# A bf16 transformer layer on eight cores: the second norm's modulation as eight passes of 128 columns with per-partition factors

**Profiler page.** The page is one execution under the profiler, slowest core; times in us unless marked ns, Lnnn a source line. Parts: engine busy times, 40 slices in busy tenths (PEclk is TensorE's granted clock), DMA queues, the critical chain, the costliest instruction groups (busy, mean ns, idle before and its releaser), DMA issues.

```text
span 1030.0 us, 20024 instructions; the slowest of 8 cores (1020.7 to 1030.0 us)
## 1 busy us (share of the span) xinstructions
PE 880.1 (85%) x6820; PEld 497.8 (48%) x6820; DVE 703.1 (68%) x1092; ACT 536.3 (52%) x861; POOL 358.4 (35%) x399
## 2 busy tenths in 40 slices
PE   0279999898637787587998999999999999999993
PEld 0234444345326676583544555555555555555541
DVE  4345575665465588563897887976866866776786
ACT  1022333424438688584656555555645555555663
POOL 3012023022011112100004655665655655654773
PEclk9999999999867899899998999999999999999997
DMA  8996144143254855903421507015007007000224
GB/s 167 173 207 158 50 111 108 46 112 72 88 96 65 119 68 66 150 4 104 143 82 27 87 2 123 1 26 98 1 1 123 1 1 123 2 1 1 82 82 164
DMA packets 57028, 80.75 MB, mean 78 GB/s; under 512 B 4449, under 2 KB 41569, under 8 KB 56930
## 3 DMA queue, kind: packets, MB, share of 16 engines
q0 software_dynamic: 40512, 41.75, 26.7%
q1 hardware_dynamic: 16418, 37.73, 12.0%
HBM read 99.38 MB, written 8.39 MB: 105 GB/s over the span
## 4 chain that ended last, share of the span: by engine, by line
PE 63%; DVE 12%; DMA 8%; ACT 7%; issue 7%; POOL 1%; DVEq 0%; another core or an unknown queue 0%; ACTq 0%; POOLq 0%; SPq 0%
PE psbig L676 13%; PE psbig L683 13%; PE psbig L697 13%; PE psbig L488 11%; DMA sb_wm<-w_mod 4%; ACT sb_pT L759 4%; DMA sb_wmS<-w_mod 3%; PE psbig L644 3%; PE psbig L571 3%; PE psbig L604 2%; DVE sb_xm L1030 1%; DVE sb_gl L1018 1%; DVE sb_pT L957 1%; DVE sb_xm L992 1%; ACT sb_gl L794 1%
## 5 line engine op out<-in xcount | busy, mean ns | idle before, releaser
L1106 POOL TENSOR_TENSOR sb_vl<-sb_vl,sb_v 128x410 f32<-128x410 f32 (+1 forms) x110 | 120.9, 1099 | 281.2 <-DVE sb_vl L1024 281.2
L697 PE MATMUL psbig<-sb_wdn,sb_hid 128*128 128x512 bf16 x704 | 167.5, 383 | 9.8 <-POOL sb_hid L1113 8.8
L676 PE MATMUL psbig<-sb_h2T,sb_wupg 128*128 128x412 bf16 (+1 forms) x880 | 172.0, 339 | 1.3 <-DVE sb_gl L1021 1.3
L683 PE MATMUL psbig<-sb_h2T,sb_wupv 128*128 128x412 bf16 (+1 forms) x880 | 171.1, 337 | 0.0
L488 PE MATMUL psbig<-sb_hT,sb_win 128*128 128x512 bf16 (+3 forms) x672 | 134.9, 354 | 12.6 <-DVE sb_hT L873 3.6
L759 ACT ACTIVATE sb_pT<-psbig 128x896 bf16<-128x896 f32 (+1 forms) x136 | 117.2, 903 | 52.6 <-PE psbig L604 48.0
L1113 POOL TENSOR_TENSOR sb_hid<-sb_sl,sb_vl 128x410 bf16<-128x410 f32 (+1 forms) x110 | 133.0, 1209 | 23.1 <-POOL sb_vl L1106 22.8
L794 ACT ACTIVATE sb_gl<-psbig,sb_fcb,sb_fcw 128x410 f32<-128x410 f32 (+1 forms) x110 | 75.7, 689 | 101.5 <-PE psbig L676 101.4
L676 PEld LDWEIGHTS psbig<-sb_h2T,sb_wupg 128*128 128x128 bf16 x880 | 86.1, 98 | 76.0 <-issue 3.6
L1030 DVE TENSOR_TENSOR sb_xm<-psbig,sb_xm 128x1024 f32<-128x1024 f32 x96 | 116.0, 1215 | 6.2 <-PE psbig L697 6.1
L683 PEld LDWEIGHTS psbig<-sb_h2T,sb_wupv 128*128 128x128 bf16 x880 | 86.0, 98 | 67.1
(11 more groups left out here) (133 smaller groups left out, 1184.4 us busy)
## 6 DMA issues: line engine op xcount, KB each, us to landing
sb_xt<-x SPq DMA_DIRECT2D x19, 512.0 KB, 5.2
sb_wm<-w_mod POOLq DMA_DIRECT2D x16, 512.0 KB, 7.1
sb_xr<-x SPq DMA_DIRECT2D x16, 512.0 KB, 3.8
out<-sb_xm SPq DMA_DIRECT2D x16, 512.0 KB, 2.6
sb_wupg<-w_up POOLq DMA_DIRECT2D x4, 1024.0 KB, 11.3
sb_wupv<-w_up POOLq DMA_DIRECT2D x4, 1024.0 KB, 15.5
sb_wdn<-w_down POOLq DMA_DIRECT2D x4, 1024.0 KB, 19.7
sb_bst<-btab SPq DMA_DIRECT2D x8, 448.0 KB, 4.7
```

What stands on the lines that cost most here:

```text
L676: mm = T.matmul(PS[bg][:, 0:no + 2], wupg[s][:, kc, i * 128:(i + 1) * 128], h2T[:, kc, o0:o0 + no + 2], start=(kc == 0), stop=(kc == 7))
L683: mm = T.matmul(PS[bg + 1][:, 0:no + 2], wupv[s][:, kc, i * 128:(i + 1) * 128], h2T[:, kc, o0:o0 + no + 2], start=(kc == 0), stop=(kc == 7))
L697: mm = T.matmul(PS[b0 + half][:, :], hid[:, i, t * 128:(t + 1) * 128], wdn[s][:, i, half * 512:(half + 1) * 512], start=(i == 0), stop=(i ...
L1106: G.tensor_tensor(vl[k][:, 0:no], vl[k][:, 0:no], v2[k][:, 0:no], ALU.add).then_inc(g_va, 1)
```

**Old kernel.**

| what | value |
|---|---|
| median of 3 runs (lowest, highest) | 1032.14 us (1031.97, 1033.59) |
| profiled execution: its own time | 1031.02 us |
| its span on the slowest core (core 3; all: 1020.7 to 1030.0) | 1030.0 us |
| TensorE matmul busy | 880.1 us (85%) |
| VectorE busy | 703.1 us (68%) |
| ScalarE busy | 536.3 us (52%) |
| GpSimd busy | 358.4 us (35%) |
| mean granted TensorE clock, core 3 | 0.960 |
| chain that ended last | TensorE 63%, VectorE 12%, DMA 8%, ScalarE 7%, issue 7% |

**Computes.**

```python
h = modulate(rms_norm(x, g_norm1), sh1, sc1)             # modulate(h, shift, scale) = h*(1+scale)+shift
q, k, v, a, g = jnp.split(h @ w_in, SPLITS, axis=-1)
...                                                      # neighbourhood attention y_na, Conformer convolution y_cv
x = x + gt1 * (jnp.concatenate([y_na, y_cv], axis=-1) @ w_out)
h2 = modulate(rms_norm(x, g_norm2), sh2, sc2)            # the modulation that the change touches
x = x + gt2 * conv_ffn(h2, w_up, ffn_w, ffn_b, w_down)   # up, width-3 depthwise conv, silu(gate)*val, down
return rms_norm(x, g_final)
```

**Modification.** Before, VectorE writes a tile of `h2T` in two passes of 1024 columns: a product from PSUM with the factors `A2` broadcast along the tokens, and a sum over the result with `SH2` broadcast likewise, with a wait between them. After, it does so in eight passes of 128 columns; each multiplies one chunk by `A2[:, kc]` and adds `SH2[:, kc]`, both given as one value per partition. The semaphore `v_hm2` that stood between product and sum is gone. TensorE's transposes of tile i, which waited for the product of the tile two before, wait for its finished modulation, and so does the first `down`.

```diff
@@ TensorE, step n2c
-                        q.wait_ge(v_hm2, i - 2)
+                        q.wait_ge(v_h2, i - 2)
@@ TensorE, step down
                     if m < 2:
-                        q.wait_ge(v_hm2, NOWN)
+                        q.wait_ge(v_h2, NOWN)
@@ VectorE, step n2c
                     q.wait_ge(v_A2, 1)
                     q.wait_ge(p_n2, i + 1)
-                    V.tensor_tensor(hv, PS[6 + (i + 1) % 2].bitcast(BF16)[:, 0:1024].rearrange("p (c t) -> p c t", t=128),
-                                    A2[:].unsqueeze(2).broadcast_to([128, 8, 128]), ALU.mult).then_inc(v_hm2, 1)
-                    q.wait_ge(v_hm2, i)
-                    V.tensor_tensor(hv, hv, SH2[:].unsqueeze(2).broadcast_to([128, 8, 128]), ALU.add).then_inc(v_h2, 1)
+                    tps = PS[6 + (i + 1) % 2].bitcast(BF16)
+                    for kc in range(8):
+                        op = V.tensor_scalar(hv[:, kc, :], tps[:, kc * 128:(kc + 1) * 128], A2[:, kc:kc + 1], SH2[:, kc:kc + 1],
+                                             ALU.mult, ALU.add)
+                    op.then_inc(v_h2, 1)
```

More of the change, by code:

```diff
@@ L407, in build @@
             sem("v_" + n) for n in ("w4", "ln", "ws", "qb", "q0", "pb", "rec", "on", "yT")]
-        v_h20, v_xh, v_xm, v_rst2, v_hm2, v_h2, v_ds = [sem("v_" + n) for n in ("h20", "xh", "xm", "rst2", "hm2", "h2", "ds")]
+        v_h20, v_xh, v_xm, v_rst2, v_h2, v_ds = [sem("v_" + n) for n in ("h20", "xh", "xm", "rst2", "h2", "ds")]
         v_g1, v_gl, v_vl, v_dn, v_fin = [sem("v_" + n) for n in ("g1", "gl", "vl", "dn", "fin")]
```

**After the run.** Change in run time: -0.31%.

The changed kernel takes 1028.66 us (median of ten executions) against 1032.87 us for the kernel before, run beside it. The ratio is 0.9969 with a 95% interval of 0.9960 to 0.9978, which is 3.2 us (2.3 to 4.1 us) less. Four of the ten executions before and two of the ten after ran in a slower state of the chip, at 1080 to 1160 us; the medians count them, the ratio and the 3.2 us leave them out.

The account below looks back on a forecast made before the run. VectorE, about 2.06 us late, was taken to set the projection stage's end. Last add 2 us earlier plus 2 us counted from the modulations before the MLP: 1032.1 - 4 = 1028.1 us, range 1025.6 to 1031.7 us.

Parts of the forecast that it names:

- VectorE's lag: End of projection stage: VectorE, behind since the down-weight passes, ends it about 2.06 us late; repaid, last add 2 us earlier.
- The price of a pass: Modulation in the projection stage: a new pass takes 0.29 us, 0.21 us start to start; eight take 1.7 us, 0.75 us less.
- The term of 2 us behind the last add: Between last add and VectorE's first MLP work: four tiles' modulations shrink by up to 3 us, 2 us counted.
- The way to the other side: Projection stage: passes without overlap, 0.36 us each, VectorE 4.1 us a tile against TensorE's 3.9; about 1037 us; slower 0.07.

**Why the prediction was right, and which of its terms was not.**

**The cause: VectorE's lag, right.** The prediction said that VectorE, behind since its three passes over the down weights, sets the end of the projection stage, and that a cheaper modulation repays the lag. With the narrow passes for tiles 3 to 12 alone, the last residual add starts 3.73 us after the last tile's first projection matmul and not 5.68 us, and the stretch from that matmul to the MLP's fifth gate product falls from 25.11 to 23.17 us on every core. Taking the three passes out of the kernel before, with its modulation untouched, does exactly the same. This is the main cause of the measured gain: 1.94 of the 2.44 us that the traces show. The lag was put at 2.06 us, from the matmuls' end; 1.95 us of it could be repaid, since the add starts 0.11 us after that end even when it waits for TensorE.

**The price of a pass, too low but sufficient.** The prediction built a 128-column pass from a small read of PSUM (176 ns), columns at 0.48 ns and 50 ns for two factors: 0.29 us long, 0.21 us from start to start, 0.75 us saved a tile. Measured were 0.34 us and 0.25 us, and adds that followed each other at 3.66 us follow at 3.21 us where VectorE sets the pace: 0.45 us saved a tile. Each pass overlaps the next by 0.09 us, as the older operations did by 0.08 us, so that part held. The prediction counted five tiles behind the weight passes to repay the lag; four modulations stand there. Inside the projection stage neither error touched the time, because the saving began while the weight passes still ran (the lag behind the last of them was 1.45 us and not 2.79 us), and at the last add but one VectorE had caught up. An estimate from these numbers: a pass 0.05 us dearer costs 0.40 us more a tile and would save only 0.05 us of it, so most of the lag would have stayed.

The Trainium skill, VectorE: DVE Perf Modes, "The TRN2 errata", gives 120 cycles and, without a faster mode, one per column for a read from PSUM, which makes 258 ns for 128 columns at 0.96 GHz, an estimate by that page; the measured distance of 251 ns agrees. The same section, on sources in SBUF, warns that many small tiles each pay a fixed latency, and advises at least 512 elements. These passes read PSUM, and they do pay for being small: eight of them take 2.01 us, where the old product did the same 1,024 columns in 1.21 us. The tile is still 0.45 us cheaper, because they spare the second pass of 1.23 us over the result.

**The term of 2 us behind the last add was mis-sized.** The prediction let up to 3 us of VectorE's work vanish between the last add and the MLP, and counted 2 us of it. Four modulations at 0.45 us are 1.8 us, and VectorE's last modulation did end 9.45 us after the last add in place of 11.21 us. Of this the traces give only 0.49 us back, as the mean of eight cores:

- The MLP's fourth unit (a gate and a value product) no longer waits for VectorE, which had put it back by 0.88 us a core before.
- The first gate product comes 1.75 us earlier and not 1.95 us: 0.20 us go to the last tile's transposes, which now wait for a whole modulation and not for its product. The semaphore was in the diff, and the prediction did not price it.
- The first unit of the MLP takes 4.25 us in place of 4.06 us, 0.19 us given back.

So 1.95 - 0.20 + 0.88 - 0.19 = 2.44 us, as measured. With the narrow passes for the last four tiles alone the stretch fell by 0.86 us. What capped the term was TensorE's clock. TensorE waits 3.29 us for the last scaled tiles and is then granted half its clock (0.50), so the first unit takes 4.25 us in the mean against 2.79 us at full clock. Before, that cost was hidden behind VectorE: the first unit took 3.72 to 4.48 us, and the stretch was 25.1 us on all cores. After, it is what binds, and the stretch ranges from 21.76 to 23.33 us. When 14 matmuls that nobody reads kept TensorE busy ahead of that wait, the clock stayed at 1.00 and the stretch was 21.37 us on all cores. That is 3.74 us under the kernel before, 1.95 us for the lag and 1.79 us for the four modulations, nearly the 2 us counted.

**The sum.** The prediction's 4 us against 3.2 us timed (2.3 to 4.1 us) looks like a small error, but its parts were 1.95 us in place of 2.06 us and 0.49 us in place of 2 us. The traces account for 2.44 us. The remaining 0.8 us is within the interval of the timing and is claimed for nothing. That the two medians, 1032.87 and 1028.66 us, lie 4.2 us apart is no support for the 4 us.

**The way to the other side** asked for passes that do not overlap and cost 0.36 us each. A pass does last 0.34 us, close to that, but starts 0.25 us after the one before it. An estimate: eight passes end to end would take 2.72 us and a tile 3.92 us, just over TensorE's 3.90 us. By that estimate the overlap is what let VectorE catch up.

**Left open.** The run with narrow passes for tiles 3 to 12 was timed at 4.0 us (2.4 to 5.7 us) less, which is more than the 1.94 us of its stretch; with one profile of each kernel, and stage starts that differ by some us between executions, the surplus could not be placed.

**What to carry to other kernels.**

When an engine is nearly as busy as the one that paces a stage, look for what put it behind once. Inside that stage a saving on every tile is worth the lag that stands at its end and nothing more: here 0.45 us a tile repaid it as well as the 0.75 us that were forecast would have. A saving behind the last wait is capped by what the other engine does meanwhile: here TensorE restarted at half clock, and that, not VectorE, bounded the next stage as soon as VectorE was quicker. In an experiment that mixes an old and a new form, carry each form's own waits: one inherited semaphore made a wait of 1.2 to 1.6 us, and the stretch was 0.68 us longer with it than without. And look at the end of the kernel as well as at the place of the change.

**What the runs showed of the hardware.**

- Eight passes of 128 columns on VectorE, bf16 from PSUM with two per-partition factors, last 0.34 us each and start 0.25 us apart; together they are cheaper (2.01 us) than two passes of 1024 columns with broadcast operands (2.46 us).
- Behind an idle gap of 3.29 us TensorE was granted half its clock (0.50) on all eight cores of the changed kernel, and the cost differed by core: the first MLP unit took 3.34 to 4.91 us, against 2.79 us at 1.00. With the gap filled, the stretches of eight cores agreed within 0.02 us.
- In the run with narrow passes for the first twelve tiles, the cores ended 1.1 to 1.5 us later after their last finishing pass than in the others. It is also the only run with an instruction fetch in its last 3 us (a packet on DMA queue 14, 2.4 to 2.7 us before the end of each core); in the others the last fetch lies over 14 us before the end. A fetch near the end may cost that much; no run isolated it.
